# Six unused 448-column products in each attention step without a q group

**Trace summary.** How to read it: one execution, slowest core, us unless ns; L and a number is a source line. 1 busy time by engine, 2 the same in 40 slices (tenths; PEclk the granted TensorE clock), 3 DMA queues, 4 the chain that set the end, 5 groups by cost and what they waited for, 6 DMA issues and landing times.

```text
span 646.1 us, 10444 instructions; the slowest of 8 cores (635.5 to 646.1 us)
## 1 busy us (share of the span) xinstructions
PE 603.6 (93%) x3973; PEld 552.1 (85%) x3973; DVE 444.8 (69%) x834; ACT 360.0 (56%) x695; POOL 71.4 (11%) x88
## 2 busy tenths in 40 slices
PE   2899999999998999999999999899889999988995
PEld 2799988887876798999999999887579998987995
DVE  4672898734446785879986677766528788887674
ACT  3456654543243474667765565665437766666563
POOL 0040000500002330000000111143003000000121
PEclk9999999999998999999999999999669999999898
DMA  5887248423420189777867567753108787877881
GB/s 148 244 276 230 98 137 253 129 87 112 131 66 0 59 198 182 226 226 223 239 212 220 153 207 224 200 165 117 46 27 249 207 245 227 252 226 229 233 251 42
DMA packets 31450, 113.04 MB, mean 175 GB/s; under 512 B 3528, under 2 KB 3992, under 8 KB 31400
## 3 DMA queue, kind: packets, MB, share of 16 engines
q1 hardware_dynamic: 31256, 111.84, 59.1%
q10 hardware_dynamic: 144, 0.53, 0.3%
HBM read 110.25 MB, written 2.33 MB: 174 GB/s over the span
## 4 chain that ended last, share of the span: by engine, by line
PE 66%; DMA 13%; DVE 13%; ACT 3%; issue 3%; SPq 1%; POOL 0%; DVEq 0%; ACTq 0%
PE psum L793 27%; PE psum L794 12%; DMA raw<-in_weights 11%; PE psum L745 6%; PE psum L746 6%; PE psum L747 6%; DVE ring_lo L1147 6%; PE psum L1051 1%; DMA raw<-in_xt 1%; PE psum L1070 1%; PE psum L1050 1%; DMA raw<-in_xm 1%; DVE hid L1244 1%; DVE hid L1506 1%; ACT ring_hi L386 1%
## 5 line engine op out<-in xcount | busy, mean ns | idle before, releaser
L386 ACT ACTIVATE ring_hi<-raw 128x1024 fp32r<-128x1024 f32 x193 | 201.7, 1055 | 125.4 <-DMA raw<-in_weights 80.4
L1147 DVE TENSOR_TENSOR ring_lo<-raw,ring_hi 128x1024 fp32r<-128x1024 f32 x193 | 235.1, 1228 | 46.0 <-ACT ring_hi L386 45.9
L793 PE MATMUL psum<-xa,ring_hi 128*128 128x448 f32 (+1 forms) x864 | 247.6, 361 | 8.5 <-DVE hid L1244 4.7
L794 PE MATMUL psum<-xa,ring_lo 128*128 128x224 f32 (+1 forms) x864 | 214.6, 248 | 0.0
L793 PEld LDWEIGHTS psum<-xa,ring_hi 128*128 128x128 f32 x864 | 162.2, 188 | 18.6 <-DVE hid L1244 6.2
L794 PEld LDWEIGHTS psum<-xa,ring_lo 128*128 128x128 f32 x864 | 165.3, 191 | 0.0
L793 PE MATMUL psum<-hid_hl,ring_hi 128*128 128x448 f32 (+1 forms) x352 | 102.2, 365 | 2.8 <-DVE hid_hl L1514 2.2
L794 PE MATMUL psum<-hid_hl,ring_lo 128*128 128x224 f32 (+1 forms) x352 | 88.2, 251 | 0.0
L793 PEld LDWEIGHTS psum<-hid_hl,ring_hi 128*128 128x128 f32 x352 | 68.2, 194 | 6.2 <-DVE hid_hl L1514 2.6
L794 PEld LDWEIGHTS psum<-hid_hl,ring_lo 128*128 128x128 f32 x352 | 69.3, 197 | 0.0
L745 PE MATMUL psum<-wk_hi,ring_hi 128*128 128x264 f32 x112 | 33.9, 303 | 14.3 <-DVE wk_lo L1179 11.0
(11 more groups left out here) (300 smaller groups left out, 892.9 us busy)
## 6 DMA issues: line engine op xcount, KB each, us to landing
raw<-in_weights SPq DMA_DIRECT2D x184, 512.0 KB, 4.9
x_stats<-in_x_rows SPq DMA_DIRECT2D x7, 512.0 KB, 6.8
raw<-in_xm SPq DMA_DIRECT2D x7, 512.0 KB, 5.5
raw<-in_xt SPq DMA_DIRECT2D x6, 512.0 KB, 7.4
h<-in_h SPq DMA_DIRECT2D x1, 896.0 KB, 10.8
small<-in_small SPq DMA_DIRECT2D x1, 842.5 KB, 8.0
y<-y SPq DMA_DIRECT2D x2, 288.0 KB, 2.2
c_sample<-in_cs_in ACTq DMA_DIRECT2D x1, 514.0 KB, 3.6
```

Source lines behind the costliest of these rows:

```text
L386: act.activation(hi, x, ACT.Copy).then_inc(w_hi, 1)
L793: pe.matmul(out[:, 0:2 * n], hi, x[:, k, :, c0:N0], start=first, stop=False)
L794: return pe.matmul(out[:, 0:n], lo, x[:, k, 0, c0:N0], start=False, stop=last)
L1147: dve.tensor_tensor(lo, x, hi.bitcast(F32), ALU.subtract).then_inc(w_lo, 1)
```

**Starting point.**

| | value |
|---|---|
| median of 3 runs | 646.92 us |
| the profiled execution's own time | 647.89 us |
| its span on the slowest core (core 4) | 646.1 us |
| spans of the 8 cores | 635.5 to 646.1 us |
| mean granted clock of TensorE, by core | 0.964 to 0.977 |
| TensorE busy | 603.6 us (93%) |
| VectorE busy | 444.8 us (69%) |
| ScalarE busy | 360.0 us (56%) |
| GpSimd busy | 71.4 us (11%) |
| HBM read | 110.25 MB, 174 GB/s over the span |

**Task.**

```python
def swa_prompt(xn, w_q, sinks, w_o, k_meta, v_meta, k_real, v_real):
    ...
    q = rope((xn @ w_q).reshape(B, S, B_Q_HEADS, B_HEAD_DIM), META + jnp.arange(S))
    ...
    s_meta = jnp.einsum('bnqkgd,bjkd->bkgnqj', q, k_meta).astype(jnp.float32) * scale
    s_loc = jnp.einsum('bnqkgd,bnjkd->bkgnqj', q, kb).astype(jnp.float32) * scale
    ...
    p_meta, p_loc = sink_softmax(s_meta, s_loc, mask, sinks_r)
    out = (jnp.einsum('bkgnqj,bjkd->bnqkgd', p_meta, v_meta.astype(jnp.float32))
           + jnp.einsum('bkgnqj,bnjkd->bnqkgd', p_loc, vb.astype(jnp.float32)))
    return out.reshape(B, S, B_Q_HEADS * B_HEAD_DIM).astype(xn.dtype) @ w_o
    ...
# layer 1, then:  h = h + swa(...);  h = h + swiglu(rmsnorm(h, norm_ffn[l]), w_gate_up[l], w_down[l])
```

**Patch.** In each of the steps 8 to 12 TensorE issues three products with 448 moving columns at the start of the step (in step 8, behind the half swap) and three more between the scores and the transposes. They multiply a block of the activations `xa` by itself in one pass and write to PSUM bank 2, which nothing reads until the third output group overwrites it. In step 8 TensorE also waits until the last values of the q groups' bank 2 have been taken.

```diff
+            def keep_clock(i, n):
+
+                if i >= N_Q1:
+                    for _ in range(n):
+                        pe.matmul(psum[:, (G_Q1 + 6) % 4, 0:2 * N0], xa[:, 0, 0, 0:P], xa[:, 0, :, :], start=True, stop=True)
+
             for i in range(N_ATT):
                 if i < N_Q1:
                     group(G_Q1 + i, AT["q1", i], xa, 4 if i == 0 else None, OWN0)
                 if 0 <= i - 1 < N_Q1:
                     swap_halves(N_KK + i - 1, (G_Q1 + i - 1) % 4, 2 * N1, N1)
+                if i == N_Q1:
+                    pe.wait_ge(ev, G_Q1 + 7)
+                keep_clock(i, 3)
                 if at_step(i - 4):
                     values(i - 4)
                 for n in abreast(i - 2)[0:1]:
                     scores(n)
+                keep_clock(i, 3)
                 if at_step(i - 3):
                     probs_t(i - 3)
                 for n in abreast(i - 2)[1:]:
```

**Predicted.** TensorE was taken as bound by its own clock and the softmax chain in turn. Gains of 3.3 us in attention and 1.6 in the first output group, 4.9 together, less 0.3, gave 642.3 us (range 638.8 to 648.0).

**Outcome.** The edit saved 0.77% of the run time.

The kernel with the products takes 641.10 us (median of 10 runs, 639.60 to 642.94), the kernel before 646.61 us in the runs beside it. The ratio is 0.9923 with a 95% interval of 0.9907 to 0.994, so 5.0 us are won (3.9 to 6.0). The profiled execution took 639.6 us; its slowest core is core 0.

What follows compares the result with a forecast made beforehand.

Steps and rivals of the forecast that it cites:

- The clock is what binds, and dense products hold it up: From the last q group to the first output groups: thirty products keep TensorE at 2.4 GHz instead of about half.
- Attention wins 3.3 us, less 0.3 for overrun waits: Attention's low-clock stretch takes about 15.8 us instead of 19.1; 0.3 us is taken off for waits that the products overrun.
- Old work shrinks, new work fills the waits: In attention's low-clock stretch, 15.23 us of TensorE work shrink to 9.5; 6.3 us of new products mostly fill the waits.
- The first output group wins 1.6 us: The first output group's 16 matmuls take 2.0 us at the full clock's pace instead of 3.6 at the low one's.
- The rest moves forward as a whole: After the first output group frees the DMA ring, the whole rest of the kernel moves forward by 4.9 us.
- The strongest way to the other side: In attention, products don't hold the clock, take 0.34 us each, 10.2 in all, only 3.87 hidden by waits: about 653.3 us.

**Why the prediction was right, and where its terms were off.**

The main cause is the granted clock of TensorE. In the kernel before it falls from 1.00 to about 0.50 (2.4 to 1.2 GHz) when the q groups end, and stays there, on the slowest core from about 456.5 to 480.3 us, through the rest of attention and the first output groups. In the profiled execution six products of 448 columns per step keep it up on five of eight cores throughout, and on the other three but for some 3.5 us. That it is the clock, and not the added wait or another order of the work, was shown by thirty products of 16 columns in the same places: the clock fell to 0.50 all the same, and the time was 1.0033 times that of the kernel before (1.0011 to 1.0055), where the change's is 0.9923 (0.9907 to 0.994). Three of them held TensorE at the low clock for 0.74 us, as long as three of the change do at the full one (0.71 us), so it is not their delay either. The kernel before shows the clock's part without any edit: on core 3 the granted clock was 1.00 until 464 us and fell some 10 us after the last half swap, where on the others it fell after 3 to 6 us, and attention took 19.92 us there against 21.60 to 22.62.

The Trainium skill, page "TensorE: Matmul & The Clock Gate", section "What's actually happening", says that TensorE's clock has these two levels and that recent activity chooses between them. On the two levels the traces agree: on core 4 the stretches of the low clock read 0.50 or 0.51 and those before and behind 1.00 or 0.99.

Step by step:

- *The clock is what binds, and dense products hold it up.* Right on five cores; on three it still fell once, behind the value products of the sample softmax. On these, attention takes 20.3 us instead of 18.9, so 1.35 us are lost, and the slowest core of the profiled execution was one of them (it had also reached the last half swap late, at 456.05 us against 448.7 to 451.5 on the others).
- *Attention wins 3.3 us, less 0.3 for overrun waits.* About right on core 4, from whose rows it was worked out, and too high on the mean. From the last half swap to the first output product core 4 took 22.31 us before and 18.92 after, 3.4 us less; the eight cores took 21.72 and 19.42, 2.3 us less. Two terms were off: core 4's attention had been 0.6 us longer than the mean, and the clock was not steady on three cores, which costs 0.5 us on the mean. The five cores that kept it gained 2.8 us against the mean before.
- *Old work shrinks, new work fills the waits.* Right as a mechanism. On core 4, from the last half swap to the end of the first output group, 26.01 us became 20.94: waits went from 4.67 to 0.52 us, the products took 30 x 0.24 = 7.2 us, and so TensorE's own work fell from 21.34 to about 20.42 - 7.2 = 13.2 us. Two sizes were off and met. In the part of attention that had been at the low clock, own work was to shrink by a ratio of 1.6, taken from one pair of rows, from 15.23 to 9.5 us; it fell to about 15.44 - 27 x 0.24 = 9.0, a ratio of 1.7. A product was set at 0.21 us and took 0.24.
- *The first output group wins 1.6 us.* Right: 3.70 to 2.02 us, 1.7 less. The step stopped one group short: the second group too had started at the low clock, and went from 2.63 to 1.98 us, 0.65 less, which the sum had left out.
- *The rest moves forward as a whole.* It does: from the end of the output groups to the end of the kernel the cores took 148.2 us before and 147.6 after, with 145.6 to 152.4 us between cores, so the difference of 0.6 is not read as an effect.

Two errors thus met: 0.7 us too much in attention, 0.65 too little behind it. The sum of the three stretches is 2.30 + 1.68 + 0.65 = 4.6 us, which is what was forecast (4.6), and the measured gain is 5.0 us (3.9 to 6.0). That the sum agrees so well is in part luck.

- *The strongest way to the other side, that the products don't hold the clock and cost time at its low level, to 653.3 us.* The full-size products held it for the most part, so the whole way was not tried with them, but its price per product was too low: with only the three products at the start of each step the clock fell, and there three took 1.42 us, 0.47 each and not 0.34, because the ratio from start to start is 2.0 and not 1.6. With 0.47 in the same sum the way leads to about 657 us, an estimate. With 16 columns they did fail to hold it, and then cost 2.8 us in attention; the way existed, and half as many full-size products (three per step) were already too few: the clock fell on all cores, the first output group took 3.7 us on seven of them, and the time was 0.9964 of the kernel before.

The gain is a balance, not a gift of idle time. With sixty products the clock was up on all cores through the whole stretch, but attention took 24.15 us, and the time was that of the kernel before (0.9985, 0.9963 to 1.0008). With the products of the last two steps left out, attention took 19.35 us, the output groups started at the low clock (3.70 us), and the ratio was 0.9942 (0.9922 to 0.9962). This interval overlaps that of the change, so which of the two is better stays open.

**What to carry to other kernels.**

Where dense matmuls give way to a chain of short ones and softmax waits, read the granted clock by stretch, not its mean: a mean of 0.97 hid some 24 us at half speed, and the dense work that followed paid for it too. Products that nobody reads can be worth their time if the clock they hold up serves more work than they take, so work out both sides: here 8.1 us of work saved and 4.2 us of waits filled against 7.2 us of products on one core. Try more than one dose, since half as many lost the clock and twice as many spent all that it gave.

**What the runs showed of the hardware.**

- The clock can stay at its low level although TensorE is hardly ever without work: with products of 16 columns it was 0.50 in stretches in which TensorE was, by its rows, busy for 5.00, 4.87 and 4.70 of 5 us. The Trainium skill, page "TensorE: Matmul & The Clock Gate", section "HAM oscillation — how this bites in real kernels", tells of a clock lost to long waits for DMA between bursts of matmuls. Here it was lost with no such wait: the longest one of TensorE between the last q group and the output projection was 0.87 us on seven cores before the change and 1.28 us on core 3, both for VectorE (the rows of cores 4 and 3 stand below).
- A product of 16 columns with its own weight load is not cheap: three hold TensorE for 0.36 us at the full clock and 0.74 us at the low one, where three of 448 columns hold it for 0.71 us at the full clock and 1.42 us at the low one.
- Cores that run the same program lose the clock at different places: before the change it fell 3 to 10 us after the last half swap, with the change three of eight lost it once, and with half the products one of eight had it back by the first output group.

```profile
466.81 1.07 PE L1074 MATMUL psum<-small,probs_s 64*80 64x64 f32 x8 [0.87 <-DVE probs_s L319]
...
465.96 1.07 PE L1074 MATMUL psum<-small,probs_s 64*80 64x64 f32 x8 [1.28 <-DVE probs_s L319]
```
